# Key normalisation of the RWKV mixer: logarithm and exponential on ScalarE in place of square root and reciprocal

**Profiler page.** The page is one execution under the profiler, slowest core; times in us unless marked ns, Lnnn a source line. Parts: engine busy times, 40 slices in busy tenths (PEclk is TensorE's granted clock), DMA queues, the critical chain, the costliest instruction groups (busy, mean ns, idle before and its releaser), DMA issues.

```text
span 2190.7 us, 28058 instructions
## 1 busy us (share of the span) xinstructions
PE 2062.1 (94%) x10284; PEld 1700.4 (78%) x10284; DVE 1501.9 (69%) x1765; ACT 1145.3 (52%) x1371; POOL 116.0 (5%) x124
## 2 busy tenths in 40 slices
PE   8899889989999999889978999999999999999997
PEld 7767777779998757677867888788787888878785
DVE  3334545655553433644648999899998999999996
ACT  2112224444441112224427777777777877787785
POOL 0110230000000110221000000000000000000000
PEclk9999899989998999899989999999999999999998
DMA  8243103535553234102346989899998999999893
GB/s 306 78 141 115 39 1 118 190 115 192 174 190 108 95 123 147 39 1 103 128 144 244 373 322 384 305 375 351 347 375 307 374 329 372 350 336 377 323 374 122
DMA packets 212826, 486.79 MB, mean 222 GB/s; under 512 B 10528, under 2 KB 14752, under 8 KB 212544
## 3 DMA queue, kind: packets, MB, share of 16 engines
q1 hardware_dynamic: 207936, 481.37, 60.9%
q10 hardware_dynamic: 4736, 3.40, 0.5%
HBM read 483.69 MB, written 1.05 MB: 221 GB/s over the span
## 4 chain that ended last, share of the span: by engine, by line
PE 82%; DVE 11%; issue 4%; ACT 3%; POOL 1%; DMA 0%; DVEq 0%; ACTq 0%; POOLq 0%
PE bank L514 9%; PE bank L1088 8%; PE bank L1090 8%; PE bank L1089 8%; PE bank L520 4%; PE bank L1081 4%; PE bank L1083 4%; PE bank L1082 4%; PE bank L802 2%; PE bank L930 2%; PE bank L972 2%; PE bank L824 2%; DVE split L2060 2%; PE bank L931 2%; PE bank L932 2%
## 5 line engine op out<-in xcount | busy, mean ns | idle before, releaser
L2060 DVE TENSOR_TENSOR split<-slab,split 128x1024 fp32r<-128x1024 f32 x672 | 799.5, 1221 | 48.4 <-ACT split L1503 28.6
L1503 ACT CAST split<-slab 128x1024 fp32r<-128x1024 f32 x672 | 697.3, 1051 | 153.6 <-PE bank L1090 94.2
L1088 PE MATMUL bank<-split 128*128 128x512 f32 x896 | 356.6, 398 | 13.1 <-DVE split L2060 13.0
L1090 PE MATMUL bank<-split 128*128 128x512 f32 x896 | 350.7, 391 | 0.0
L1089 PE MATMUL bank<-split 128*128 128x512 f32 x896 | 349.6, 390 | 0.0
L1785 DVE TENSOR_TENSOR split<-slab,split 128x1024 fp32r<-128x1024 f32 x138 | 168.1, 1224 | 145.4 <-ACT split L1382 144.7
L1382 ACT CAST split<-slab 128x1024 fp32r<-128x1024 f32 x138 | 143.9, 1049 | 193.7 <-PE bank L932 70.1
L514 PE MATMUL bank<-hT,slab 128*128 128x256 f32 x960 | 217.2, 388 | 0.0
L1088 PEld LDWEIGHTS bank<-split 128*128 128x128 f32 x896 | 168.7, 188 | 51.3 <-DVE split L2060 17.6
L514 PEld LDWEIGHTS bank<-hT,slab 128*128 128x128 f32 x960 | 186.3, 195 | 25.9
L1090 PEld LDWEIGHTS bank<-split 128*128 128x128 f32 x896 | 168.5, 188 | 36.6
(11 more groups left out here) (338 smaller groups left out, 2812.1 us busy)
## 6 DMA issues: line engine op xcount, KB each, us to landing
slab<-in_moe_wg SPq DMA_DIRECT2D x112, 1024.0 KB, 7.3
slab<-in_moe_wu SPq DMA_DIRECT2D x112, 1024.0 KB, 7.5
slab<-in_moe_wd SPq DMA_DIRECT2D x112, 1024.0 KB, 7.1
slab<-in_w_in SPq DMA_DIRECT2D x32, 2048.0 KB, 7.8
slab<-in_w_branch SPq DMA_DIRECT2D x6, 2048.0 KB, 7.9
slab<-in_ffn_wg SPq DMA_DIRECT2D x5, 2048.0 KB, 7.7
slab<-in_ffn_wu SPq DMA_DIRECT2D x5, 2048.0 KB, 7.7
slab<-in_ffn_wd SPq DMA_DIRECT2D x5, 2048.0 KB, 8.7
```

Of the source, the lines that this page charges most:

```text
L1088: mm(out[:, :], e_xh[:, par, kt, :], hi[:, ws], start=kt == 0, stop=False)
L1090: m = mm(out[:, :], e_xh[:, par, kt, :], lo[:, ws], start=False, stop=kt == KT - 1)
L1503: up(copy(ring(i)[0], e_raw[h % RAW][:, (i % 2) * QUARTER:(i % 2 + 1) * QUARTER]), "m_hi")
L2060: up(TTo(lo, e_raw[h % RAW][:, (i % 2) * QUARTER:(i % 2 + 1) * QUARTER], plain(hi), ALU.subtract), "m_lo")
```

**Old kernel.**

| | before |
|---|---|
| median of 3 runs | 2183.64 us (2183.2 to 2190.76) |
| the profiled execution, own time | 2192.57 us |
| its span in the trace | 2190.7 us |
| TensorE busy, matmuls | 2062.1 us (94%) |
| VectorE busy | 1501.9 us (69%) |
| ScalarE busy | 1145.3 us (52%) |
| chain of work that ended last | PE 82%, DVE 11%, issue 4%, ACT 3% |
| mean granted TensorE clock | 0.968 of full speed |

**Computes.**

```python
kk = heads(k * k_k)
kk = kk * lax.rsqrt(jnp.maximum(jnp.sum(kk * kk, -1, keepdims=True), 1e-24))
```

**Change tried.** ScalarE's square root becomes two ScalarE passes in place over the same tile: the natural logarithm and then the exponential of minus half of it, with a semaphore between the two. VectorE's reciprocal falls away. The semaphore `kkr` that VectorE waits for comes from the second pass. Nothing else is moved.

```diff
-           kksq=1, kkmax=2, kkr=1, rk=1, ar=2, kb=2, ...
+           kksq=1, kkmax=2, kkln=1, kkr=1, rk=1, ar=2, kb=2, ...
...
                 need(act, "kkmax", l, 2)
-                up(A(w_sq, w_sq, ACT.Sqrt), "kkr")
+                up(A(w_sq, w_sq, ACT.Ln), "kkln")
+                own(act, "kkln")
+                up(A(w_sq, w_sq, ACT.Exp, scale=-0.5), "kkr")
...
                 need(dve, "kkr", l, 1)
-                step(V.reciprocal(c1024(sq), c1024(sq)))
                 step(TTo(c1024(kk), c1024(kk), c1024(sq), ALU.mult))
```

More of the change, by code:

```diff
@@ L194 @@
            rw_raw=7, raw_zero=1, xm=14, xw_tanh=1, xg_sig=1, lwz=2, lw=2, gtok=2, a_sig=4, e1=4, e2=4,
-           kksq=1, kkmax=2, kkr=1, rk=1, ar=2, kb=2, v_fin=1, vtok=2, bon=1, kb_tok=2,
+           kksq=1, kkmax=2, kkln=1, kkr=1, rk=1, ar=2, kb=2, v_fin=1, vtok=2, bon=1, kb_tok=2,
            AT=16, XTi=4, Xi=4, LTm=24, P1=24, Xu=20, XTc=20, XTu=4, w_tok=2, u_tok=2, S_zero=1, Sbd=2,
```

**Predicted.** The prediction took TensorE to set the run's end and VectorE's key chain to bound the changed part; about 3.8 + 3.4 + 2 = 9 us off 2183.6 us gave 2174.6, forecast as 2175 us, range 2169 to 2181 us.

**Effect.** New time over old: 0.9955, so close to no change.

| | before | after |
|---|---|---|
| median (22 runs each, same chips) | 2190.88 us (2182.63 to 2194.13) | 2177.39 us (2172.82 to 2184.98) |
| ratio, after to before | | 0.9955, 95% interval 0.9944 to 0.9965 |
| the profiled execution, own time | 2192.57 us | 2172.82 us |
| its span | 2190.7 us | 2170.9 us |

The change makes the kernel faster by 0.45%, about 9.9 us (7.7 to 12.3 by the interval). The two medians lie 13.5 us apart: seven runs of the kernel before lie at 2182.6 to 2184.0 us and fifteen at 2188.7 to 2194.1 us, so its median, in the upper group, lies above its mean. The ratio is that of the means, 2188.76 and 2178.91 us.

What follows compares the result with a forecast made beforehand.

Steps and rivals of the forecast that it cites:

- The chain, "4.2 us earlier": VectorE's key arithmetic, each layer: 6.6 us reciprocal less 1.1 us ScalarE pass and 1.3 us table load; key multiply 4.2 us earlier.
- the guess that the exponential would need a table load of its own in the open: ScalarE, each layer: the exponential's table load, 1.28 us, is not hidden; without it the key multiply would start 5.5 us earlier.
- Layer 0, "3 to 4.2 us": TensorE's 2.91 us idle before the core's first product goes; the rest comes through masks and row transposes, 3 to 4.2 us.
- Layer 1, "about 3.4 us": The core starts as before, but TensorE's 3.37 us wait for VectorE before the row transposes closes, about 3.4 us.
- The clock, "2 us in all": TensorE's granted clock, 0.57 and 0.54 after the two pauses, may stay up some microseconds more without them: 2 us in all.
- The sum, "9 us": Whole kernel: about 3.8 us for layer 0, 3.4 us for layer 1 and 2 us of clock, about 9 us.
- 0.73 within 0.5%: Whole kernel: chance 0.73 that time changes by at most 0.5%, against 0.25 faster and 0.02 slower by more.
- The start of the sum: The time of the kernel before from which the forecast subtracted its gain: 2183.6 us.
- The way to a slower kernel: Shifted pauses leave the next dense stretch at half clock in both layers, 10 us taking 20 each: 2197 us; slower, chance 0.02.

**Why the prediction was right in its path and wrong in its clock term.**

- **The main cause** of the gain is the shorter key chain on VectorE in the RWKV mixer: the reciprocal of 6.55 us gone, a ScalarE pass of 1.06 us and a table load of 1.28 us in its place. With the new operations kept, but VectorE held back by 4.30 us so that the key multiply began as late as before, the kernel took 2189.34 us against 2190.67 us, ratio 1.000, where the change alone gave 0.9955. With the change in layer 0 alone the ratio was 0.9975, in layer 1 alone 0.9973.
- **The chain, "4.2 us earlier"**: right. From the start of the first ScalarE pass to the multiply it took 7.68 us before and 3.46 us after, 4.22 us less. That holds the guess that the exponential would need a table load of its own in the open: it did, 1.28 us. The Trainium skill, "ScalarE: Activation LUTs", section "Table sets: the hidden batching unit", has logarithm followed by exponential at one load, as one set holds both. The trace differs: a load stands ahead of the logarithm and another ahead of the exponential.
- **Layer 0, "3 to 4.2 us"**: right for the path. TensorE's idle 2.91 us ahead of the core (the mixer's products head by head) went, and the row transposes, which follow the core's first products, came 4.2 us earlier in the mixer.
- **Layer 1, "about 3.4 us"**: right for the path. The core began 28.4 us into the mixer as before, TensorE's 3.37 us wait for VectorE ahead of the row transposes closed, and these came 3.5 us earlier.
- **The clock, "2 us in all"**: this is the step that failed, a term without a sum behind it. In layer 1 TensorE ran at about half clock (1.2 GHz) behind the pause before, 0.54 and then 0.50 of full speed over 10 us, and at full clock there after. Mixer 1 ended 7.3 us earlier, and 3.8 us of that come on top of the 3.5 us of path. Idle matmuls put into the old pause of layer 1, with the old path, shortened that mixer by 3.7 and 3.8 us in two kernels. In layer 0 2.1 us come on top of the 4.2 us of path. There the clock still fell, but its mean over the 24 us from the core's start rose from 0.72 to 0.86. This part is less sure, as mixer 0 with the old path took from 153.5 to 154.5 us in four kernels. Together that is 5.9 us of clock in the mixers and not 2. The clocks that the prediction named already pointed higher: 4 us at 0.57 and 5 us at 0.54 are, by estimate, 1.7 + 2.3 = 4.0 us lost against full clock, and the low clock of layer 1 did not end there.
- **The sum, "9 us", and "0.73 within 0.5%"**: the time, 2177.39 us, fell in the range of 2169 to 2181 us, and the ratio is worth 9.9 us. Neither shows that the terms were right: in the mixers the path is 7.7 us where the prediction has 7.2, the clock 5.9 us where it has 2, and their sum of 13.6 us is more than the ratio shows. The prediction gave its greatest chance to a change that stays inside 0.5%, but the kernel is clearly faster, and that bound lies inside the measured interval (0.35% to 0.56%); the medians (2190.88 and 2177.39 us) are 0.6% apart. The start of the sum was off too: the 2183.64 us were the median of three runs that reached from 2183.2 to 2190.76 us, and the median of 22 was 2190.88 us. From that start 9 us less would have been 2182 us, outside the range. That the range held the time is luck: a start that was too low made up for a gain that was too small.
- **The way to a slower kernel**, half clock in the dense stretches behind the mixers: it did not come. From the first merge product of layer 0 to the next mixer the profiled executions took 508.5 us before and 504.7 us after, and from that of layer 1 to the last matmul 1157.7 and 1157.2 us.
- **Left open**: how much of the clock's 5.9 us in the mixers reaches the end. Less the 7.7 us of path, the ratio leaves 2.2 us for it, the medians 5.8 us. The kernels with three idle matmuls kept 3.7 and 3.8 us in mixer 1, but their ratios were 1.0010 (0.9997 to 1.0022) with them in both layers and 0.9991 (0.9976 to 1.0007) in layer 1 alone.

**What to carry to other kernels.**

When a vector engine's chain holds up TensorE, price the removed instruction by how far it moves the wait that ends last, and then look at the granted clock in the stretch behind that wait: here the low clock behind a 3.4 us pause was worth as much to its mixer as the pause (3.8 and 3.5 us), though no total showed the clock's part by itself. Read both from the stage, between two fixed instructions, and not from the spans of two executions, which differed by 6.4 us in stages that the change does not touch. A start that rests on three runs spread over 7.6 us can't carry a forecast of 9 us: widen the range by it.

**What the runs showed of the hardware.**

- A VectorE reciprocal is dear: 6.55 us for 128x1024 and 4.30 us for 128x664 in float32, against 1.22 us for a product of two 128x1024 tiles.
- A switch of ScalarE's table cost 1.31 us from the end of the logarithm (209.87 + 1.06 = 210.93) to the start of the exponential (212.24), the load's 1.28 us and nearly nothing else. The Trainium skill, "ScalarE: Activation LUTs", section "What ACT_TABLE_LOAD costs", puts the load at about 1283 ns, which agrees, and adds a drain of about 1380 ns, which this trace does not show.
- A 128x512 float32 matmul is two TensorE rows in the trace: three idle ones showed as x6 and took 2.84 us in the pause of layer 1.
- The granted clock of the same code differs from one kernel to another. Layer 0 was the same in the kernel before and in the one with idle matmuls in layer 1 alone; in the 24 us from the start of the core its clock was 0.72 and 0.65 of full speed, and its mixer took 153.5 and 154.4 us.
